# Gate and up projections of a decoder layer: 41 of 44 feature blocks by a 2x2 block scheme with seven products

### Which function is being tuned?

```python
x = layer_norm(DEEPNORM_ALPHA * x + mix, ln1_g[l], ln1_b[l])

# ---- SwiGLU channel mixer ----
f = (jax.nn.silu(x @ w_gate[l]) * (x @ w_up[l])) @ w_down[l]
x = layer_norm(DEEPNORM_ALPHA * x + f, ln2_g[l], ln2_b[l])
```

### What was edited?

Features of `x1T` are cut in two halves of 8 slices, tokens in two halves of 512. Gate and up columns of a block and these halves make a 2x2 by 2x2 block product. Blocks 0 to 2 are computed as before; the other 41 take seven products of 8 matmuls (128x128 by 128x512) each, 56 in place of 64, into four banks. Sums of `x1T` halves (`xs`, and two differences in place) are made once; sums and differences of a block's weights are made by VectorE for each block (`weight_sums`, partly in place in `gu`, partly in one of two buffers `ws`). VectorE and ScalarE combine the banks. The rest of the diff moves buffers: the first down weights `wd0` in four parts loaded by themselves, `wdA`, `wdB`, `Y0`, `Yr`, `ln2g` and `ln2b` at other places, and the residual loads a piece at a time.

```diff
-GU_ORDER = [(f, tb) for tb in range(2) for f in range(3)] + [(f, tb) for f in range(3, NF) for tb in range(2)]
+NC = 3
+GU_ORDER = [(f, tb) for tb in range(2) for f in range(NC)]
...
+    xs = A("xs", [128, 3, 8, 512], BF16, 96 * K)
+    XP, XQ, XR = xs[:, 0, :, :], xs[:, 1, :, :], xs[:, 2, :, :]
+    ws = [A(f"ws{i}", [128, 24, 128], BF16, (150 - 6 * i) * K) for i in range(2)]
+    tmp = [[A(f"{n}{i}", [128, 512], F32, (156 + 8 * i + 2 * j) * K) for j, n in enumerate(("sa", "sb", "su", "sg"))]
+           for i in range(2)]
+    wd0 = [A(f"wd0{i}", [128, 11, 256], BF16, off * K) for i, off in enumerate((196, 172, 188, 144))]
+    wdb = [A("wdA", [128, NF, 256], BF16, 150 * K), A("wdB", [128, NF, 256], BF16, 96 * K)]
...
 # TensorE
+                def product(ps, w, x, start, stop, done):
+                    for k in range(8):
+                        ins = e.matmul(ps[:, :], lhsT=w(k), rhs=x(k), start=start and k == 0, stop=stop and k == 7,
+                                       skip_group_check=not start)
+                    ins.then_inc(done, 1)
+
+                T0, T1_ = slice(0, 512), slice(512, 1024)
+                for i, f in enumerate(range(NC, NF)):
+                    w, s = gu[f % 3], ws[i % 2]
+                    b1, b2, b5, b6 = [begin((m, f)) for m in ("m1", "m2", "m5", "m6")]
+                    e.wait_ge(ws_ready, i + 1)
+                    if i == 0:
+                        e.wait_ge(xs_ready, 3)
+                    product(b1, lambda k: s[:, 16 + k, :], lambda k: XP[:, k, :], True, True, m1_done)
+                    product(b2, lambda k: w[:, k, 0:128], lambda k: XQ[:, k, :], True, True, m2_done)
+                    product(b5, lambda k: w[:, 8 + k, 128:256], lambda k: XR[:, k, :], True, True, m5_done)
+                    if i == 0:
+                        e.wait_ge(xs_ready, 4)
+                    product(b6, lambda k: s[:, k, :], lambda k: x1T[:, k, T1_], True, True, full[PS["m6", f][0]])
+                    if i == 0:
+                        e.wait_ge(xs_ready, 5)
+                    e.wait_ge(s1_ready, i + 1)
+                    product(b1, lambda k: s[:, 8 + k, :], lambda k: x1T[:, 8 + k, T0], False, True, full[PS["m1", f][0]])
+                    e.wait_ge(s2_ready, i + 1)
+                    product(b2, lambda k: w[:, 8 + k, 0:128], lambda k: x1T[:, 8 + k, T1_], False, True, full[PS["m2", f][0]])
+                    e.wait_ge(t_ready, i + 1)
+                    product(b5, lambda k: w[:, k, 128:256], lambda k: x1T[:, k, T0], False, True, full[PS["m5", f][0]])
...
 # ScalarE
+                for i, f in enumerate(range(NC, NF)):
+                    S1, S2, U, G = tmp[i % 2]
...
+                    e.wait_ge(m1_done, i + 1)
+                    e.copy(out=S1[:, :], in_=bank(("m1", f))[:, :]).then_inc(s1_ready, 1)
+                    e.wait_ge(m2_done, i + 1)
+                    e.copy(out=S2[:, :], in_=bank(("m2", f))[:, :]).then_inc(s2_ready, 1)
+                    e.wait_ge(c11_ready, i + 1)
+                    e.activation(out=U[:, :], in_=U[:, :], func=AF.Silu).then_inc(sg_ready, 1)
+                    e.activation(out=G[:, :], in_=bank(("m2", f))[:, :], func=AF.Silu).then_inc(free[PS["m2", f][0]], 1)
...
 # VectorE
+                def weight_sums(i):
+                    f = NC + i
+                    w, s = gu[f % 3], ws[i % 2]
+                    e.wait_ge(gu_in[f % 3], 16 * (f // 3 + 1))
...
+                    if i >= 2:
+                        wait_full(e, ("m5", f - 2))
+                    e.tensor_tensor(out=s[:, 0:16, :], in0=w[:, :, 0:128], in1=w[:, :, 128:256], op=ALU.add)
+                    e.tensor_tensor(out=s[:, 16:24, :], in0=w[:, 0:8, 0:128], in1=w[:, 8:16, 128:256],
+                                    op=ALU.add).then_inc(dve_ws, 1)
+                    e.wait_ge(dve_ws, i + 1)
+                    e.tensor_tensor(out=w[:, 0:8, 128:256], in0=w[:, 0:8, 128:256], in1=w[:, 8:16, 128:256], op=ALU.subtract)
+                    e.tensor_tensor(out=w[:, 8:16, 0:128], in0=w[:, 8:16, 0:128], in1=w[:, 0:8, 0:128],
+                                    op=ALU.subtract).then_inc(ws_ready, 1)
...
+                for i, f in enumerate(range(NC, NF)):
...
+                    e.wait_ge(m5_done, i + 1)
+                    e.wait_ge(s2_ready, i + 1)
+                    e.tensor_tensor(out=S2, in0=b5, in1=S2, op=ALU.add).then_inc(t_ready, 1)
+                    e.wait_ge(s1_ready, i + 1)
+                    e.wait_ge(t_ready, i + 1)
+                    e.tensor_tensor(out=S1, in0=S1, in1=S2, op=ALU.subtract).then_inc(dve_step, 1)
+                    steps += 1
+                    wait_full(e, ("m6", f))
+                    e.wait_ge(dve_step, steps)
+                    e.tensor_tensor(out=S1, in0=b6, in1=S1, op=ALU.add).then_inc(free[PS["m6", f][0]], 1)
+                    wait_full(e, ("m1", f))
+                    e.tensor_tensor(out=U, in0=b1, in1=S2, op=ALU.subtract).then_inc(free[PS["m1", f][0]], 1)
+                    wait_full(e, ("m2", f))
+                    wait_free(e, ("m1", f))
+                    e.tensor_tensor(out=U, in0=b2, in1=U, op=ALU.add).then_inc(c11_ready, 1)
+                    if f + 1 < NF:
+                        weight_sums(i + 1)
+                    wait_full(e, ("m5", f))
+                    e.wait_ge(sg_ready, i + 1)
+                    e.tensor_tensor(out=hT_ap(f, slice(0, 512)), in0=b5, in1=U, op=ALU.mult).then_inc(h_done, 1)
+                    wait_free(e, ("m6", f))
+                    e.tensor_tensor(out=S1, in0=b5, in1=S1, op=ALU.add).then_inc(free[PS["m5", f][0]], 1)
+                    wait_free(e, ("m5", f))
+                    wait_free(e, ("m2", f))
+                    e.tensor_tensor(out=hT_ap(f, slice(512, 1024)), in0=S1, in1=G, op=ALU.mult).then_inc(h_done, 1)
...
 # GpSimd's DMA queue
                 for f in range(NF - 3):
-                    wait_full(e, ("up", f, 1))
+                    wait_full(e, ("up", f, 1) if f < NC else ("m5", f))
                     load_gu(f + 3)
...
+                    if f == 8:
+                        load_wd0(0)
+                wait_full(e, ("m5", NF - 3))
+                load_wd0(1)
+                wait_full(e, ("m5", NF - 2))
+                load_wd0(2)
+                load_wd0(3)
+                e.wait_ge(m5_done, NF - NC)
+                load_wd(1)
+                e.wait_ge(h_done, 2 * (NF - NC))
+                load_wd(2)
```

More of the change, by code:

```diff
@@ L216, in build_program, with wd_of @@
     hTa = A("hTa", [128, 32, 1024], BF16, 0)
-    hTb = A("hTb", [128, 12, 1024], BF16, 96 * K)
-    sgt = [A("sgt0", [128, 512], F32, 196 * K), A("sgt1", [128, 512], F32, 198 * K)]
+    hTb = A("hTb", [128, 12, 1024], BF16, 120 * K)
     sge = [A("sge0", [128, 512], F32, 32 * K), A("sge1", [128, 512], F32, 34 * K)]
-    wdb = [A("wdA", [128, NF, 256], BF16, 128 * K), A("wdB", [128, NF, 256], BF16, 150 * K)]
-    Y0 = A("Y0", [128, 8, 256], F32, 120 * K)
+    xs = A("xs", [128, 3, 8, 512], BF16, 96 * K)
[5 more added lines that the diff above has]
+    wdb = [A("wdA", [128, NF, 256], BF16, 150 * K), A("wdB", [128, NF, 256], BF16, 96 * K)]
+    Y0 = A("Y0", [128, 8, 256], F32, 180 * K)
     Y1 = A("Y1", [128, 4, 8, 256], F32, 64 * K)
     Y5 = A("Y5", [128, 8, 256], F32, 172 * K)
[L226 to L233, removed]
+    Yr = [A(f"Yr{i}", [128, 512], F32, (188 + 2 * i) * K) for i in range(4)]
+    ln2g = A("ln2g", [128, 2048], F32, 196 * K)
+    ln2bl = A("ln2bl", [128, 1536], F32, 144 * K)
+    ln2bh = A("ln2bh", [128, 512], F32, 118 * K)
+    stats_d = A("stats_d", [128, 8, 8, 6], F32, 204 * K)
+    mv_d = A("mv_d", [128, 8, 4], F32, 205 * K + 512)
+    def wd_of(c, k):
+        return wd0[k // 11][:, k % 11, :] if c == 0 else wdb[c % 2][:, k, :]
     def hT_ap(f, cs):
@@ L310, in build_program @@
         gu_in, wd_in = [sem(f"gu_in{i}") for i in range(3)], [sem("wd_in0"), sem("wd_in1")]
+        wd0_in = [sem(f"wd0_in{i}") for i in range(4)]
+        m1_done, m2_done, m5_done = sem("m1_done"), sem("m2_done"), sem("m5_done")
+        s1_ready, s2_ready, t_ready = sem("s1_ready"), sem("s2_ready"), sem("t_ready")
+        c11_ready, sg_ready = sem("c11_ready"), sem("sg_ready")
+        h_done, xs_ready, ws_ready = sem("h_done"), sem("xs_ready"), sem("ws_ready")
         y_in, out_done = [sem(f"y_in{c}") for c in range(6)], sem("out_done")
@@ L321, in build_program @@
         ln2_var, ln2_std, y_piece = sem("ln2_var"), sem("ln2_std"), sem("y_piece")
-        dve_step, act_step = sem("dve_step"), sem("act_step")
+        dve_step, act_step, dve_ws = sem("dve_step"), sem("act_step"), sem("dve_ws")
         PS = {}
@@ L691, in _ @@
                 for c, t in DN_ORDER:
[L692 to L695, removed]
+                    if t == 0 and 0 < c < 7:
+                        e.wait_ge(wd_in[c % 2], 64 * (c // 2 + (c % 2)))
                     ps = begin(("dn", c, t))
                     for k in range(NF):
+                        if (c, t) == (0, 0) and k % 11 == 0:
```

(71 more changed lines are left out.)

### Where does the old version spend its time?

The page is one execution under the profiler, slowest core; times in us unless marked ns, Lnnn a source line. Parts: engine busy times, 40 slices in busy tenths (PEclk is TensorE's granted clock), DMA queues, the critical chain, the costliest instruction groups (busy, mean ns, idle before and its releaser), DMA issues.

```text
span 1658.2 us, 26595 instructions; the slowest of 8 cores (1645.7 to 1658.2 us)
## 1 busy us (share of the span) xinstructions
PE 1606.7 (97%) x10358; PEld 972.2 (59%) x10358; DVE 558.1 (34%) x1077; ACT 280.0 (17%) x506; POOL 102.1 (6%) x148
## 2 busy tenths in 40 slices
PE   6999989999999999999999999999999999999997
PEld 2587877455555544444444444444444478888886
DVE  0272110067777777980111111111111111111178
ACT  1310101144544432341000000000000000000000
POOL 4100000000000000000010010000000000000000
PEclk9999999999999999999999999999999999999999
DMA  9999884628978485546457485444444364486443
GB/s 136 160 164 164 146 131 64 120 55 135 145 123 126 118 257 119 180 121 127 77 92 130 76 125 98 76 77 76 77 76 77 51 203 71 71 111 100 92 149 130
DMA packets 157462, 191.85 MB, mean 116 GB/s; under 512 B 55026, under 2 KB 103922, under 8 KB 155803
## 3 DMA queue, kind: packets, MB, share of 16 engines
q0 software_dynamic: 67456, 125.58, 47.3%
q1 hardware_dynamic: 86796, 59.85, 13.0%
q10 hardware_dynamic: 3087, 4.72, 1.7%
HBM read 281.30 MB, written 39.10 MB: 193 GB/s over the span
## 4 chain that ended last, share of the span: by engine, by line
PE 76%; DMA 10%; DVE 6%; issue 3%; ACT 2%; POOL 1%; SPq 1%; DVEq 0%; another core or an unknown queue 0%; ACTq 0%; POOLq 0%
PE psf L406 43%; PE psf L700 19%; PE psf L476 10%; DMA wsg<-winsg 3%; DMA kvs<-wkv 2%; DMA vd<-vst 2%; DMA T<-tz 1%; DMA validf<-valid 1%; DVE xr L1236 1%; PE psf L490 1%; DVE xr L1220 1%; DMA ln1b<-ln1b 1%; DVE xr L1240 1%; SPq L1432 1%; PE psf L541 1%
## 5 line engine op out<-in xcount | busy, mean ns | idle before, releaser
L406 PE MATMUL psf<-x1T,gu 128*128 128x512 bf16 x2816 | 611.2, 380 | 1.8 <-ACT x1T L894 1.8
L406 PEld LDWEIGHTS psf<-x1T,gu 128*128 128x128 bf16 x2816 | 276.0, 98 | 335.8 <-issue 5.9
L1263 DVE TENSOR_TENSOR hTa<-psf,sgt 128x512 bf16<-128x512 f32 x58 | 40.1, 692 | 360.5 <-PE psf L406 360.5
L912 ACT ACTIVATE sgt<-psf 128x512 f32<-128x512 f32 x82 | 49.0, 597 | 517.4 <-PE psf L406 517.4
L476 PE MATMUL psf<-xTh,ring 128*128 128x512 bf16 x512 | 126.1, 379 | 0.0
L476 PE MATMUL psf<-xTo,ring 128*128 128x512 bf16 x512 | 125.5, 379 | 0.0
L700 PE MATMUL psf<-wdA,hTa 128*128 128x256 bf16 x1024 | 117.0, 273 | 0.0
L700 PE MATMUL psf<-wdB,hTa 128*128 128x256 bf16 x1024 | 117.0, 273 | 0.0
L406 PE MATMUL psf<-ring,xTh 128*128 128x256 bf16 x1024 | 114.1, 275 | 2.3 <-DMA xTh<-xTh 2.3
L406 PEld LDWEIGHTS psf<-ring,xTh 128*128 128x128 bf16 x1024 | 100.9, 99 | 15.1 <-issue 2.5
L700 PEld LDWEIGHTS psf<-wdA,hTa 128*128 128x128 bf16 x1024 | 100.2, 98 | 11.8
(11 more groups left out here) (173 smaller groups left out, 1449.2 us busy)
## 6 DMA issues: line engine op xcount, KB each, us to landing
gu<-wgu POOLq DMA_DIRECT2D x44, 1024.0 KB, 8.6
wdA<-wd POOLq DMA_DIRECT2D x16, 704.0 KB, 14.6
wdB<-wd POOLq DMA_DIRECT2D x12, 704.0 KB, 17.5
xTh<-xTh POOLq DMA_DIRECT2D x8, 1024.0 KB, 49.4
ring<-winqk POOLq DMA_DIRECT2D x8, 1024.0 KB, 9.1
wob<-wout POOLq DMA_DIRECT2D x4, 2048.0 KB, 22.8
woc<-wob POOLq DMA_DIRECT2D x8, 1024.0 KB, 10.8
vd<-vst SPq DMA_DIRECT2D x96, 64.0 KB, 18.9
```

The lines of the kernel that those rows point to most:

```text
L406: ins = e.matmul(ps[:, 0:width], lhsT=lhs(k), rhs=rhs(k), start=(k == 0), stop=(k == n - 1))
L912: e.activation(out=sg_of(n)[:, :], in_=bank(name)[:, :], func=AF.Silu).then_inc(free[PS[name][0]], 1)
L1263: e.tensor_tensor(out=hT_ap(f, slice(tb * 512, (tb + 1) * 512)), in0=bank(name)[:, :], in1=sg_of(n)[:, :], op=ALU.mult).then_inc(free[PS[n ...
```

### What were the times without the change?

| what | value |
|---|---|
| time, median of 3 runs | 1653.15 us (1651.93 to 1654.03) |
| profiled execution, span of the slowest core | 1658.2 us |
| spans of the 8 cores | 1645.7 to 1658.2 us |
| TensorE busy | 1606.7 us (97%) |
| VectorE busy | 558.1 us (34%) |
| ScalarE busy | 280.0 us (17%) |
| granted TensorE clock, mean of a core | 0.991 to 0.997 |
| TensorE busy, 1000 to 1200 us | 200.0 us |
| VectorE busy, 1000 to 1200 us | 20.1 us |
| share of the DMA engines, 1000 to 1200 us | 0.46 |

### Faster or slower?

Slower: a run takes 5.0% more time than it did.

The kernel takes 1735.6 us (median) where the kernel before, timed beside it, takes 1652.5 us: a ratio of 1.0495, 95% interval 1.048 to 1.051, so 83 us slower, although TensorE does 328 products of 512 columns fewer (from here on, a product is one matmul of 128x128 by 128x512). The profiled execution spans 1732.7 us on its slowest core, against 1658.2 us.

A forecast was written before the change was run, and what follows sets the result against it. A loop through TensorE and VectorE was taken to set a block's period at 14.8 us, 1.0 us more than now: 41 us over 41 blocks, plus 6 us for other terms. Predicted 1700 us, range 1683 to 1750.

The forecast's parts named there:

- What is removed: TensorE, 41 blocks: 8 products of 64 fall away in each, 1.73 us a block, 71 us if TensorE never waits.
- The loop: Block period through TensorE and VectorE: 10.36 us products, 0.69 addition, 3.3 weight sums, 0.4 hand-offs; 14.8 us, 41 us over 41 blocks.
- two hand-offs: Passing work between TensorE and VectorE within the block's period, estimated at 0.2 us each.
- six new operations of 128x512: Added operations in each block, expected to matter little because they fall while TensorE works.
- The price of the weight sums: VectorE's four bf16 operations on a block's weights: about half the f32 time, 1.2 + 3 x 0.69 = 3.3 us.
- full cost: Weight sums on VectorE at f32 pace, 6.0 us: period 17.5 us and kernel 1805 us; no separate chance given.
- The step that failed: TensorE's six products of eight in each block's period: 48 times 216 ns, 10.36 us.
- The other terms: Start of the scheme, down weights landing later and GpSimd's issue of the next load inside the sums: 6 us together.
- The other side: Sums overlap the last products of the block before: period 12.1 us, kernel 1583 us; chance of faster 0.07.

The follow-up runs named there:

- gaps of 0.49 us a block: Against the kernel after, the two weight operations that write ws issued at the head of VectorE's block, the two in place in gu left behind the addition: 1618.3 us.

### Why was the prediction right, and where it fell short?

The main cause of the slowdown is the place of the four operations on the weights in VectorE's order. They stand behind an addition that needs 48 of the block's 56 products (a product is one matmul of 128x128 by 128x512), and TensorE starts the next block only behind them. That makes a loop of 14.67 us where the products alone need 12.09 and a block of the kernel before took 13.81. With the same operations issued at the head of VectorE's block, nothing else changed, the 41 blocks took 495.5 us instead of 639.6 and the kernel 1592.75 us instead of 1735.6, against 1654.75 us before. Of the stage's 73 us of loss, the saved products are -71, the loop +103, and a lower TensorE clock behind some of the gaps that the loop makes +41.

- *What is removed:* forecast 1.73 us a block, 71 us in all, if TensorE never waits. Right, as a condition: with the sums early the stage is 566.4 - 495.5 = 71 us shorter than before.
- *The loop:* forecast that the period is 48 products, one addition, the four operations and two hand-offs, 14.8 us. Right: 14.67 us wherever the clock holds. The two hand-offs, estimated at 0.2 us each, measure 0.14 us from the last difference to the next product and, as what is left of 14.67 us, 0.34 us in front of the addition (14.67 - 10.36, less the 3.97 us from the start of the addition to the next product). The six new operations of 128x512 were to matter little: apart from this addition, which is one of them, none stands in the chain of waits. Over the stage the loop made +32 us (103 - 71) where the forecast had 41: the period is a little shorter, and the last block has no sums behind it.
- *The price of the weight sums:* argued from a single cast row that bf16 operations go in about half the time, 3.3 us for all four. The number is right: 1216 ns for 2048 elements and 685 to 692 ns for 1024, 3.23 us from the start of the first to the end of the last, since successive ones overlap a little. The Trainium skill, "VectorE: DVE Perf Modes", section "The perf-mode tier table", gives tensor_tensor in bf16 twice the f32 rate, 1224 ns for 2048 elements; the trace agrees with 1216 ns. The argument from the cast row is not sound, and that it led to the right number is luck. That cast took 422 ns for 512 elements, but it has one input, in f32, in SBUF, that repeats a few values. Another cast of the kernel before, of the same shape and types but from PSUM, took 688 ns (line, busy us, mean ns):

```profile
L1038 DVE CAST KN<-psf 128x512 bf16<-128x512 f32 x8 | 5.5, 688 | 6.4 <-PE psf L476 6.4
```

So output in bf16 does not halve the time. Nor do two inputs in bf16 with output in f32: such an addition of 256 elements took 415 ns there, as an addition in f32 did (418 ns). The four operations here have both inputs and the output in bf16 and in SBUF. The case of full cost (17.5 us a block) did not come.

- *The step that failed:* the sum took every product of the period at 216 ns, "six products of eight, 48 times 216 ns, 10.36 us", in all 41 blocks, and so put the sum at 41 + 6 us. It left out what the gap does to TensorE itself. Behind 24 of the 40 gaps the granted clock was 0.50 for a stretch, products there came every 427 ns, and such a block is 1.69 us longer: 41 us that the forecast of 1700 did not have. The time lies 36 us above the forecast and not 41 mainly because the loop came out 9 us cheaper. It lies inside the range of 1683 to 1750 us by the range's width, since no term and no rival named the clock. Filling the gap with 11 products a block whose result nobody uses, with the period left at 14.67 us, gave these 41 us back (1694.0 us).
- *The other terms:* 6 us were set aside for the start of the scheme, down weights that land later and GpSimd's issue inside the sums. The wait for down weights was 6.6 us (9.1 with the sums early), and the part behind the stage took 8.0 us more than before. GpSimd's issue, 0.74 us inside the sums, cost nothing in 39 of the 40 gaps: the operation on 1024 elements that it overlaps took 0.68 us, and 0.69 us where the sums stood early and no issue overlapped it. In one gap the issue came later against the sums, the third operation on the weights began 0.35 us late, and the gap was 2.77 us; whether the issue is the cause is not shown. TensorE shows no wait at the start of the scheme.
- *The other side:* named as the sums overlapping the last products of the block before, 12.1 us a block and 1583 us. The kernel as changed does not do this, since the order is fixed in VectorE's program; with the sums moved ahead it gives 1592.75 us.

What stays open: why the clock falls behind 24 of the 40 gaps and not behind the other 16, though all but one of them are 2.42 us long. The runs show that gaps of 0.49 us a block did not bring it down, and that filled gaps did not: in both kernels the clock over the stage reads 1.00 on all eight cores.

### What carries over to other kernels?

When work moves from the bound engine to an idle one, follow the order in which the idle engine is told to do it: find its last input and its first reader, and add up the loop through both engines; here the idle engine had room (VectorE was 49% busy over the span) and the kernel still lost 83 us. Preparing the operands of the next block belongs where that engine would wait anyway, ahead of the work that ends the present block. A gap that opens on TensorE in every block can cost twice, as the idle time and as the slower products behind it: gaps of 2.42 us did here, gaps of 0.49 us did not.

### What did the runs show of the hardware that was not expected?

- Gaps as short as 2.42 us, with TensorE busy for 12 to 14 us between them, were enough for the granted clock to fall to 0.50 behind more than half of them, at 1.69 us each; over the stage the clock read 0.94. Gaps of 0.49 us in blocks of 12.74 us left it at 1.00.
- More work can be less time: 440 added products of 512 columns, with results that nobody reads, made the kernel 41.6 us faster.
- Successive VectorE operations overlap in the records: two bf16 operations of 685 to 692 ns and the one behind them start some 0.6 us apart (1015.48, 1016.09 and 1016.69), so durations summed one by one slightly overstate such a run.
